# Three stage joins of a one-layer hybrid decoder step: where the last stores are awaited and where the next stage's first data is loaded

**Trace summary.** The page is one execution under the profiler, slowest core; times in us unless marked ns, Lnnn a source line. Parts: engine busy times, 40 slices in busy tenths (PEclk is TensorE's granted clock), DMA queues, the critical chain, the costliest instruction groups (busy, mean ns, idle before and its releaser), DMA issues. The chain is left out here.

```text
span 1344.2 us, 24209 instructions
## 1 busy us (share of the span) xinstructions
PE 1117.5 (83%) x9100; PEld 834.5 (62%) x9100; DVE 572.7 (43%) x1023; ACT 460.5 (34%) x885; POOL 302.1 (22%) x323
## 2 busy tenths in 40 slices
PE   6989998798999999167776877799929989998885
PEld 6989997577787878045554555588715434443342
DVE  5412011454445554678887874422272212223220
ACT  8011100554444444466767574321200101111111
POOL 4300000000000000322333220532011332335543
PEclk9999999699998999578888789899959989999998
DMA  6321111202121030699898992963415698888311
GB/s 200 97 63 48 49 33 31 82 34 97 48 81 63 17 113 18 223 320 326 298 340 291 350 305 80 323 239 126 169 48 182 167 288 262 247 254 248 59 26 21
DMA packets 165871, 210.55 MB, mean 157 GB/s; under 512 B 24029, under 2 KB 112606, under 8 KB 165762
## 3 DMA queue, kind: packets, MB, share of 16 engines
q1 hardware_dynamic: 144514, 168.70, 38.1%
q0 software_dynamic: 18176, 34.29, 9.8%
q10 hardware_dynamic: 3072, 6.03, 1.2%
HBM read 179.68 MB, written 60.82 MB: 179 GB/s over the span
## 5 line engine op out<-in xcount | busy, mean ns | idle before, releaser
L2335 PE MATMUL ps<-ring,e_xgT 128*128 x400 | 183.9, 614 | 21.0 <-issue 15.0
L2335 PEld LDWEIGHTS ps<-ring,e_xgT 128*128 128x128 f32 x400 | 76.8, 197 | 113.1 <-issue 113.1
L640 PE MATMUL ps<-xh,a_wh 128*128 128x384 f32 (+1 forms) x288 | 100.9, 350 | 6.1 <-ACT a_ro L799 3.3
L640 PE MATMUL ps<-xl,a_wh 128*128 128x384 f32 (+1 forms) x288 | 97.0, 337 | 0.0
L640 PE MATMUL ps<-xh,a_wl 128*128 128x384 f32 (+1 forms) x288 | 96.8, 336 | 0.0
L2367 PE MATMUL ps<-ring,e_hT 128*128 x200 | 90.2, 594 | 3.4 <-DVE e_oE L2448 1.7
L2405 ACT ACTIVATE e_sg<-ps 128x256 f32<-128x256 f32 x32 | 12.2, 382 | 232.7 <-PE ps L2335 232.7
L2292 POOL DMA_INDIRECT out_y_prompt<-e_oE,slot_to x32 | 50.5, 1578 | 163.3 <-issue 133.2
L2441 DVE TENSOR_TENSOR e_hid<-e_sg,ps 128x256 f32<-128x256 f32 x32 | 13.4, 419 | 169.9 <-ACT e_sg L2405 169.9
L1186 POOL TENSOR_TENSOR h_X<-h_X,h_q 128x256 f32<-128x256 f32 (+1 forms) x56 | 44.8, 812 | 175.0 <-ACT h_X L1454 123.6
L354 PE MATMUL ps<-p_wvh,xh 128*128 128x256 f32 (+1 forms) x288 | 81.6, 283 | 0.4 <-POOL xl L308 0.4
(11 more groups left out here) (380 smaller groups left out, 2465.8 us busy)
## 6 DMA issues: line engine op xcount, KB each, us to landing
d_K<-in_cache_k SPq DMA_DIRECT2D x128, 256.0 KB, 4.1
d_V<-in_cache_v SPq DMA_DIRECT2D x128, 256.0 KB, 5.7
ring<-in_w_gate SPq DMA_DIRECT2D x16, 1024.0 KB, 6.9
ring<-in_w_up SPq DMA_DIRECT2D x16, 1024.0 KB, 10.6
ring<-in_w_down SPq DMA_DIRECT2D x16, 1024.0 KB, 12.9
zT<-a_zs POOLq DMA_DIRECT2D x12, 544.0 KB, 3.0
a_w<-in_w_in SPq DMA_DIRECT2D x12, 512.0 KB, 3.8
n_xb<-in_x_prompt SPq DMA_DIRECT2D x8, 512.0 KB, 5.9
```

The lines of the kernel that those rows point to most:

```text
L640: ins = pe.matmul(m.ps[:, 7, 0:w0], left[:, n, k, :], right[:, k, c0:c0 + w0], start=(k == 0 and j == 0), stop=(k == KD - 1 and j == 2))
L2335: ins = pe.matmul(m.ps[:, 2 + u, :], xgT[:, u, k, :], up_k[:, bass.ds(r * KD + k, 1), :].squeeze(1), start=(k == 0), stop=(k == KD - 1))
```

**Timings so far.**

| | before |
|---|---|
| median of 3 runs | 1344.59 us (1341.58 to 1351.52) |
| the profiled execution: its own time | 1346.16 us |
| the profiled execution: span of its trace | 1344.2 us |
| TensorE busy | 1117.5 us, 83% of the span |
| VectorE busy | 572.7 us, 43% |
| ScalarE busy | 460.5 us, 34% |
| GpSimd busy | 302.1 us, 22% |
| memory traffic | 210.55 MB, mean 157 GB/s |

**Task.**

```python
z = einsum("btd,dc->btc", rms(x, norm1_w), w_in)          # q, k, v of attention; q, f, i, g of HGRN2
o_da = diff_attention(zq, zk, zv, ...)                    # 4 heads; prompt causal, samples over paged keys and values
o_hg, S_new = hgrn2_scan(hq, hf, hi, hg, ...)             # 4 heads of 128 x 128 states
h = x + einsum("btc,cd->btd", concat([o_da, o_hg]), w_out)
y = h + hier_moe(rms(h, norm2_w), ...)                    # 16 experts of width 256, top 2 inside the top group
return y, k_new, v_new, S_new                             # for prompt and samples
```

**Patch.** At the first join, the last head's four stores go half to GpSimd and half to SyncE, GpSimd no longer waits for them, and attention's SyncE does before it reads v back. The first squares of attention are made in the project stage, and its first weight chunk is loaded there, into tiles that both stages share. At the second join, SyncE stores the last head's `mix_rows` in place of GpSimd, and the page table is loaded early in attention. At the third join, the mixed rows, the first rows of x and the first four chunks of `w_out` are loaded in the merged stage, into parts of the weight ring that it has stopped using; the product takes the chunks of the HGRN2 heads first, and GpSimd finishes those rows first.

```diff
 # project
+            sp.dma_start(m.aw[:, :, :], w_in_d[:, :, FIRST_Z:FIRST_Z + 128]).then_inc(m.aw_in, 16)
+            sp.wait_ge(v_read, HEADS * TILES + 2)
+            sp.dma_start(vsm[HEADS - 1, :, :], vs[0:NS, NT, 0:128]).then_inc(m.v_rest, 16)
+            sp.dma_start(zi[HEADS - 1, :, :, :], vs[:, 0:NT, 128:256]).then_inc(m.v_rest, 16)
...
-            with pool.Fori(0, HEADS) as t:
+            with pool.Fori(0, HEADS - 1) as t:
...
                 pool.wait_ge(v_stored, t * 64 + 64)
                 pool.sem_inc(v_left, 1)
+            pool.wait_ge(v_read, HEADS * TILES + 2)
+            pool.dma_start(vp[HEADS - 1, :, :, :], vs[:, 0:NT, 0:128]).then_inc(v_stored, 16)
+            pool.dma_start(m.zi[HEADS - 1, SEQ:TOK, :], vs[0:NS, NT, 128:256]).then_inc(v_stored, 16)
...
+            act.wait_ge(z_read, 2 + NC)
+            for n, s in enumerate((m.sq, m.sk)):
+                act.activation(s[:, :], (m.mixA, m.mixH)[n][:, 0, :], ACT.Square)
 # attention
+            sp.dma_start(m.pages, a.page_table.rearrange("(o b) n -> o (b n)", o=1)).then_inc(m.pages_in, 16)
...
-            load_w(0, 0)
+            sp.wait_ge(m.aw_in, 16)
+            sp.sem_inc(w_in, 16)
+            sp.wait_ge(m.v_stored, HEADS * 64 - 32)
+            sp.wait_ge(m.v_rest, 32)
+            sp.sem_inc(sp_gate, 1)
...
             sp.wait_ge(stored, 32 * HEADS + 1)
+            sp.wait_ge(head_done, HEADS + 1)
+            sp.dma_start(m.mix_rows[HEADS - 1, :, :], m.mixA[:, HEADS - 1, 0:SEQ]).then_inc(m.last_mix_stored, 16)
...
-                pool.wait_ge(head_done, h + 1 + 1)
-                pool.dma_start(m.mix_rows[h, :, :], m.mixA[:, h, 0:SEQ]).then_inc(m.mix_stored, 16)
+                if not last:
+                    pool.wait_ge(head_done, h + 1 + 1)
+                    pool.dma_start(m.mix_rows[h, :, :], m.mixA[:, h, 0:SEQ]).then_inc(m.mix_stored, 16)
...
-            load_ln_exp(nc, act)
...
-            squares(0)
+            act.sem_inc(squared[0], 1)
+            act.sem_inc(squared[1], 1)
 # merged stage
-            sp.dma_start(pt[:, :], a.page_table.rearrange("(o b) n -> o (b n)", o=1)).then_inc(pt_in, 16)
             load_v(sp, 0)
-            sp.wait_ge(pt_in, 16)
+            sp.wait_ge(m.pages_in, 16)
...
+            def mix_ahead():
+
+                wst, mixA, xb = mix_places(m)
+                sp.wait_ge(kt_ready, DB * NPG)
+                for i, c in enumerate((slice(0, 256), slice(256, SEQ))):
+                    sp.dma_start(mixA[:, :, c], m.mix_rows[:, :, c].rearrange("h p n -> p h n")).then_inc(m.mix_in[i], 16)
+                for u in range(2):
+                    sp.dma_start(xb[:, u, :], a.x_prompt[0, u * 128:u * 128 + 128, :]).then_inc(m.rows_in[u], 16)
+                sp.wait_ge(scored, DB)
+                for i in range(WS_MIX):
+                    sp.dma_start(wst[:, i, :], out_rows(a, W_ORDER[i])).then_inc(m.wo_in[i], 16)
...
+                if n == DB - 1:
+                    mix_ahead()
 # mix
-            for k in range(KD):
-                if k >= WS:
-                    sp.wait_ge(w_split, k - WS + 1)
-                sp.dma_start(wst[:, k % WS, :], wo_d[:, k, :]).then_inc(wo_in[k % WS], 16)
-                if k == 2:
-                    load_x(0)
-            load_x(1)
+            for k in range(WS, KD):
+                sp.wait_ge(w_split, k - WS + 1)
+                sp.dma_start(wst[:, k % WS, :], out_rows(a, W_ORDER[k])).then_inc(wo_in[k % WS], 16)
...
-                pe.wait_ge(mix_split, 2)
+                pe.wait_ge(mix_split, 1)
                 for n_k, k in order:
                     pe.wait_ge(w_split, n_k + 1)
+                    if n_k == HEADS:
+                        pe.wait_ge(mix_split, 2)
...
-            for i, c in enumerate((slice(0, 256), slice(256, SEQ))):
-                act.dma_start(mixA[:, :, c], m.mix_rows[:, :, c].rearrange("h p n -> p h n")).then_inc(mix_in[i], 16)
             load_ln_exp(nc, act)
```

More of the change, by code:

```diff
@@ L52 @@
 RING = 4
+WS_MIX = 4
+W_ORDER = tuple(range(HEADS, KD)) + tuple(range(HEADS))
 XR = 4
@@ L128, in build @@
         m.z_stored, m.v_stored, m.mix_stored = (ctx.enter_context(nc.semaphore(n)) for n in ("z_stored", "v_stored", "mix_stored"))
+        m.last_mix_stored, m.pages_in = (ctx.enter_context(nc.semaphore(n)) for n in ("last_mix_stored", "pages_in"))
+        m.pages = m.mixS[0:1, 0:DB * PAGES // NS, :].bitcast(I32).rearrange("p a b -> p (a b)")
+        m.wo_in = [ctx.enter_context(nc.semaphore(f"m_wo_in{c}")) for c in range(4)]
+        m.rows_in = [ctx.enter_context(nc.semaphore(f"m_x_in{c}")) for c in range(2)]
+        m.mix_in = [ctx.enter_context(nc.semaphore(f"m_mix_in{c}")) for c in range(2)]
         with ExitStack() as middle:
@@ L137, in build @@
                 m.xl = early.enter_context(nc.sbuf_tensor("xl", [128, KD, TOK], F32R))
+                m.vs = early.enter_context(nc.sbuf_tensor("vs", [128, TILES, 256], F32))
+                m.sq = early.enter_context(nc.sbuf_tensor("sq", [128, TOK], F32))
+                m.sk = early.enter_context(nc.sbuf_tensor("sk", [128, TOK], F32))
+                m.aw = early.enter_context(nc.sbuf_tensor("aw", [128, KD, 128], F32))
+                m.aw_in, m.v_rest = (early.enter_context(nc.semaphore(n)) for n in ("aw_in", "v_rest"))
                 project_phase(nc, a, out, m)
                 attention_phase(nc, a, out, m)
-            heads_and_decode_phase(nc, a, out, m)
-        with ExitStack() as late:
+            late = middle
             sb = lambda n, s, dt=F32: late.enter_context(nc.sbuf_tensor(n, s, dt))
             m.ring = sb("ring", [128, RING * (UP + DOWN)])
+            heads_and_decode_phase(nc, a, out, m)
             m.slot_from = sb("slot_from", [128, SLOTS], I32)
@@ L155, in build, with mix_places, out_rows @@
             moe_phase(nc, a, out, m)
+def mix_places(m):
+    wst = m.ring[:, UP:2 * UP].rearrange("p (c n) -> p c n", c=WS_MIX)
+    mixA = m.ring[:, 2 * UP:3 * UP].rearrange("p (h n) -> p h n", h=HEADS)
+    xb = m.ring[:, 3 * UP:3 * UP + 2 * D].rearrange("p (u d) -> p u d", u=2)
+    return wst, mixA, xb
+def out_rows(a, k):
+    return a.w_out[0, k * 128:k * 128 + 128, :]
 def scope(nc, ctx):
@@ L199, in project_phase @@
     FIRST_V = (1024, 2560)
+    FIRST_Z = 1536
     NC = len(FIRST)
@@ L203, in project_phase @@
         sb, sem = scope(nc, ctx)
-        xb = sb("n_xb", [128, XB, D])
-        junk = sb("n_junk", [128, D])
+        xb2 = sb("n_xb", [128, 2, D])
+        xb = [xb2[:, 0, :], xb2[:, 1, :], m.sk[:, 0:D], m.aw[:, :, :].rearrange("p k n -> p (k n)")]
+        junk = m.sq
         xs = sb("n_xs", [128, 2, D])
@@ L219, in project_phase @@
         wvh, wvl = sb("p_wvh", [128, KD, 256], F32R), sb("p_wvl", [128, KD, 256], F32R)
-        vs = sb("p_vs", [128, TILES, 256])
+        vs = m.vs
         x_in = [sem(f"n_x_in{u}") for u in range(XB)]
@@ L238, in project_phase @@
         xp = a.x_prompt[0, :, :].rearrange("(t p) d -> t p d", p=128)
+        vp = out.v_prompt[0, 0, :, :, :].rearrange("(t p) h e -> h p t e", p=128)
+        vsm = out.v_sample[0, :, :, :, :].rearrange("b t h e -> h (b t) e")
+        zi = m.zi[:, 0:SEQ, :].rearrange("h (t p) e -> h p t e", p=128)
         SMALL = [(m.n2w[:, :], a.norm2_w[0, :].rearrange("(c p) -> p c", p=128)),
@@ L255, in load @@
                 src = xp[t, :, :] if t < NT else a.x_sample.rearrange("b t d -> (b t) d")
-                sp.dma_start(xb[0:rows(t), t % XB, :], src).then_inc(x_in[t % XB], 16)
+                sp.dma_start(xb[t % XB][0:rows(t), :], src).then_inc(x_in[t % XB], 16)
             def load_w(t, n):
@@ L309, in _ @@
                                    ALU.subtract).then_inc(split, 1)
-            vp = out.v_prompt[0, 0, :, :, :].rearrange("(t p) h e -> h p t e", p=128)
-            vsm = out.v_sample[0, :, :, :, :].rearrange("b t h e -> h (b t) e")
-            zi = m.zi[:, 0:SEQ, :].rearrange("h (t p) e -> h p t e", p=128)
-            with pool.Fori(0, HEADS) as t:
+            with pool.Fori(0, HEADS - 1) as t:
                 pool.wait_ge(v_read, t * TILES + TILES + 2)
@@ L389, in scale_tile @@
                 act.wait_ge(x_in[b], t // XB * 16 + 16)
-                step(act.activation(junk[0:n, :], xb[0:n, b, :], ACT.Square, accum_out=ss[0:n, u:u + 1]))
+                step(act.activation(junk[0:n, 0:D], xb[b][0:n, :], ACT.Square, accum_out=ss[0:n, u:u + 1]))
                 step.wait()
@@ L397, in scale_tile @@
                     act.wait_ge(transposed, (t - 1) * 2)
-                act.activation(xs[0:n, u, :], xb[0:n, b, :], ACT.Copy, scale=rs[0:n, u:u + 1]).then_inc(xs_ready, 1)
+                act.activation(xs[0:n, u, :], xb[b][0:n, :], ACT.Copy, scale=rs[0:n, u:u + 1]).then_inc(xs_ready, 1)
             def round_w(t, n):
@@ L521, in attention_phase @@
         sb, sem = scope(nc, ctx)
-        sq, sk, rq, rk, qT, kT = (sb(f"a_{n}", [128, TOK]) for n in ("sq", "sk", "rq", "rk", "qT", "kT"))
-        v = sb("a_v", [128, NT, 128])
```

(73 more changed lines are left out.)

**Predicted.** The prediction took three block ends where TensorE stands idle, not an engine, as the bound. Gains of 6 + 2 + 5.7 + 2, about 16 us off 1344.6, gave 1329 us, range 1321 to 1338.

**Effect.** Faster: a run takes 0.96% less time than it did.

| | before | after |
|---|---|---|
| median of 14 runs each | 1346.49 us (1336.94 to 1354.12) | 1332.12 us (1327.49 to 1340.45) |
| ratio to before, 95% interval | | 0.9904 [0.9884, 0.9925] |
| the profiled execution: its own time / span | 1346.16 / 1344.2 us | 1340.45 / 1338.8 us |
| TensorE busy | 1117.5 us | 1132.2 us, 85% |
| memory traffic | 210.55 MB | 210.56 MB |

The change gained 0.96%, about 13 us. The profiled execution of after is the longest of its 14, so the two spans differ by only 5.4 us. In it the products of the project stage ended at 231.6 us, where they ended at 228.6 before; in another trace with the same project stage (w8, further down) they ended at 228.3, so these 3.0 us are scatter between executions. Where the time went is therefore read from the joins, each from the work that ends before it to the work that starts behind it.

The account below looks back on a forecast made before the run.

Parts of the forecast that it names:

- the first join: From project stage to attention: squares and first weights ready, GpSimd ends after two issues, means start near 234.6; 6 us gained.
- Second join: From attention to merged stage: with SyncE storing, 3.3 us after GpSimd's issue shrink towards 0.3; 2 us counted.
- the store's place in front of the next loads: At the second join, SyncE's store stands before the next stage's first loads; allowing for it, 2 us were counted.
- Third join: From merged to mix stage: mixed rows and weights loaded early, TensorE starts about 842 instead of 847.7; 5.7 us gained.
- the path of table load, rounding and split: At the third join, 1.28, 1.06 and about 1.2 us from 838.3 lead to TensorE's start at about 842.
- the further 2 us for later weights: Behind the third join, later weights land with less traffic beside them; 2 us more gained.
- The other side (1348 us): Strongest opposing case: earlier key pages and 5 MB of early loads give the gains back; no separate chance stated.
- early loads hold back the last part of the merged stage: Part of the opposing case: 5 MB of early loads hold back the merged stage's last stores; no separate size.
- the key pages delay the gate rows: Part of the opposing case: key pages, asked for earlier, delay gate rows that ScalarE needs first; no separate size.

Follow-up runs that it names:

- w8: The changed kernel with all eight chunks of the output weights loaded early in the merged stage instead of four; ratio to the kernel before 0.987 [0.9844, 0.9896].

**Why the prediction came close, and which steps missed.**

The forecast was 1329 us, about 16 us off; measured were 1332 us and a ratio of 0.9904 [0.9884, 0.9925], some 13 us; at 0.96% the gain lies just under the 1% above which the forecast put its chance of 0.66. The main cause is the one forecast: TensorE stood idle at three stage ends, and the change made these gaps shorter, by 4.2 us (12.2 to 8.0 us idle), 3.1 us (19.4 to 16.3) and 6.0 us (first tile ready 24.2 to 18.1 us after the stage before). Their sum, 13.3 us, agrees with the measured gain; 10.2 us, without the second, which stays the uncertain one, lies just inside its interval (10.1 to 15.6). For the first and third it was shown that the gap depends on the part: with it undone, the gap was back at 12.2 and 24.2 us. The time of the whole kernel doesn't resolve one part alone: with the first, the second or the third undone the ratios were 0.9918, 0.9893 and 0.9930, and each interval holds 0.9904. Two comparisons show that the first and third are not taken back. Between the old first join and one where SyncE makes all four of the last head's stores, the gap shrank by 8.2 us and the mean time by 8.0 (95% interval 2.8 to 13.1). And behind the first tile of the mix stage the rest of the kernel took 481.3 to 484.0 us in eight traces, with the early loads or without.

That the sum came so close is in part luck. Of its terms the first join was put 1.8 us too high (6 for 4.2), the third 1.7 too high (7.7 for 6.0) and the second, if it reaches the end, 1.1 too low (2 for 3.1).

Step that missed, the first join: the forecast held that "a block whose end follows a GpSimd store costs 3.3 us from the end of that issue", and so 6 us gained. The 3.3 us were taken from the second join, behind another store. Here the next stage starts 5.6 us after GpSimd's last issue, before the change and after it. What the traces show in its place is that the end of a stage follows the landing of GpSimd's store. Where the program itself doesn't wait for the store, the next stage began 0.9 us behind the landing in both places: at the second join before the change (landed 2.9 us after the start of its issue) and at the first join after it (last store landed 5.2 us after the start of its issue). Not waiting for the stores in the program thus gained about 1.1 us, from 2.1 us behind the landing to 0.9, and not the whole wait, because the end of the stage waited for the landing all the same. The landing itself came 0.8 us earlier, counted from TensorE's last product (7.7 to 6.9 us). The largest part is the table load and squares: the 2.45 us from the next stage's first instruction to the first means fell to 0.2. Together these are the 4.2 us. With SyncE making all four of the last head's stores, the idle time fell from 8.0 to 4.0 us and the ratio was 0.9857 [0.9827, 0.9887]. The trace before held a warning: the same distance, last issue to next stage, could have been read at this join itself, 232.74 to 238.37.

Second join: the forecast was that the 3.3 us between GpSimd's issue and the next stage shrink towards 0.3 once SyncE stores, with 2 us gained once the store's place in front of the next loads is counted. The next stage now starts 0.9 us after VectorE's last row, and the gain at the place was 3.1 us; the store in front cost less than feared. Whether these 3.1 us reach the end was not settled. With this join undone the ratio was 0.9893 [0.9863, 0.9923], no loss; done alone it gave 0.998 [0.9951, 1.0008], the 2.7 us of the middle of an interval that holds zero. The stage behind it took 286 to 296 us in eight traces, early start or late.

Third join: the path of table load, rounding and split was right; the first product starts 4.0 us after the stage, 5.4 us earlier (5.7 forecast). The term that missed is the further 2 us for later weights: only 0.6 us came. ScalarE still waited 1.2 to 1.9 us for each of the last four chunks of the output weights, but those waits were not the reason. With all eight chunks loaded early they were gone, and the first tile was ready 18.05 us after the stage instead of 18.14. The splits on VectorE take 1.62 us in the median while GpSimd works beside them, against 1.23 before the change, so that the last of them ended 17.0 us after the stage, and 16.0 with all eight chunks early. GpSimd's own setup, for which VectorE waits before it adds the first tile to x, ends last: 18.0 us after the stage in both kernels.

The other side (1348 us) had two fears. That early loads hold back the last part of the merged stage was tested: it took 32.9 us with them and 32.6 without, and in eight traces its length went with TensorE's granted clock, from 30.9 us at 0.92 to 32.9 at 0.81. That the key pages delay the gate rows showed only in tenths: ScalarE waited 1.73 us for the first of them and 0.80 for a later one after the change, 1.49 and 0.48 before. Whether the pages or SyncE's store in front did that was not separated.

**What to carry to other kernels.**

A wait removed from a program is worth little where the end of the stage waits for the same transfer (about 1.1 us here); read at that very join when the last store lands and how long after that the next stage begins, and move the last stores to a queue that does not hold the end. Work that the next stage would do first (table load, squares, first weights) is better done in an engine's idle time before the join. Once the loads are early, look which engine ends last behind them before loading still more.

**What the runs showed of the hardware.**

Where a stage's last store came from GpSimd and the program didn't wait for it, the next stage began 0.9 to 1.1 us after the landing of that store, in six cases of five traces, though counted from the end of the issue the distance was 5.6 to 5.8 us for the value stores and 3.3 us for one store of mixed rows. Where GpSimd's program waited for the landing first, the next stage began 1.9 to 2.1 us after it (three traces). With SyncE's store last, the next stage began before the data had landed: at the first join TensorE started at 232.84 us while the stores moved until about 234.7, and at the second join it began 0.9 us after VectorE's last row, at 542.08, as the store's data began to move. That GpSimd's rows are short (0.92 and 0.54 us) and end long before the transfer agrees with the Trainium skill, Perfetto Trace Analysis, section "DMA Instruction — SWDGE (GPSIMD)": the end shown for such an instruction is that of writing the descriptors, not of moving the data. No run changed the landing alone; that the end of the stage waits for it is read from these distances.

VectorE's subtraction of two SBUF tensors took 1.21 to 2.3 us beside GpSimd's work and 1.22 to 1.72 before, when less of that work fell beside it. The Trainium skill, GPSIMD Engine Reference, section "Key points", says that GpSimd shares its SBUF interfaces with VectorE and contends with instructions that have two SBUF inputs; the medians, 1.62 and 1.23 us, agree.

The merged stage, with the same instructions, took 285.9 to 296.2 us in eight executions. TensorE's mean granted clock in it lay between 0.78 and 0.82 of full speed; the two longest busy times, 209.8 and 210.0 us, came with 0.78 and 0.80. In its second round, near 630 us, one group of 16 products took 1.85 us in four of these traces and 3.42 us in the other four. A difference of 3 us there can't be read from one trace.
